# One-core block kernel: GpSimd makes the low part of every third column in the down product

## The chip, the core and the metric

The kernel runs on one core of one Trainium2 chip, as one program. The metric is device time in microseconds, median of the runs shown. TensorE (PE) multiplies; ScalarE (ACT), VectorE (DVE) and GpSimd (POOL) work elementwise; SyncE (SP) issues most loads. GpSimd also issues the indirect DMAs.

## The reference

The reference is a small network of three layers over 256 tokens of width 1024. The first block holds a gated and an attention branch and then a mixture of 16384 experts, two of whose tables (`expert_u`, `expert_v`, 64 MB each) every run reads whole:

```python
def block(xb):                                   # 128 tokens at a time
    q = (xb @ w_query).reshape(PEER_TOKEN_BLOCK, PEER_HEADS, 2, D_KEY // 2)
    s = jnp.einsum('thpc,pkc->thpk', q, sub_keys).astype(jnp.float32)
...
    e = (jnp.take_along_axis(i1, ci // PEER_TOPK, axis=-1) * N_KEYS
         + jnp.take_along_axis(i2, ci % PEER_TOPK, axis=-1))
    g = jax.nn.softmax(sc, axis=-1)
    u = expert_u[e]
    act = jax.nn.gelu(jnp.einsum('td,thkd->thk', xb, u).astype(jnp.float32))
    return jnp.einsum('thk,thkd->td', (g * act).astype(xb.dtype), expert_v[e])
```

Two more layers follow (`hybrid_layer`: two kinds of attention, an output projection, a layer norm). All data is float32.

## The kernel before

A float32 product is made of float32r operands: an operand is a high part (the value, rounded to float32r) and a low part (what is left). The high part is a copy by ScalarE, the low part a subtraction `ring - ringh` by GpSimd or VectorE.

All weights go through one ring of three slots (`ring`, `ringh`, `ringl`, each 3 x 128 x 1024 float32). A unit is one slot's filling, 512 KB, numbered u; its slot is u % 3. For each unit SyncE issues the load when the low part of unit u - 3 is made (`lo_done`), ScalarE makes the high part when the load has landed (`slot_in`) and TensorE is done with unit u - 3 (`unit_used`), then the low part is made (`hi_done` releases it, `lo_done` counts it), then TensorE uses both.

The stages: the first block's products (to about 160 us of the profiled execution), the up product with the 128 columns of `expert_u` (to about 549 us, all low parts by GpSimd: L522 to L527), with top-k selection and gates on VectorE beside it, the down product with the 128 columns of `expert_v` (549 to 878 us), and the two layers. A column n of the down product is unit U_DOWN + n. `down` (L829) uses it in eight pairs of products: 448 columns of HP (low and high part of the 224 tokens' gated activations, `HP[:, part, :]`) against the high part of the weights, and 224 columns against their low part.

The order of the work around the change, each queue in its own order:

- SyncE (L455 to L463): for each column a wait for `lo_done` of the column three before, and its load.
- ScalarE (L1363 to L1378), step n, after TensorE finished column n: `column_high(n + 2)` (HP's high part), then `next_high` (high part of the weights of column n + 3, which waits for its load).
- VectorE (L1817 to L1824), step n: `column_low(n + 2)` (L1779, HP's low part), then `next_low` (L1774, low part of the weights of column n + 3), and in every third step from 26 on `add_gathered` (L1803) with the small product `gate_gathered` (L1787) for the next one.
- GpSimd (L528 to L561): low parts up to column 2, then for the last 32 tokens, which don't go through HP, 32 indirect gathers of 128 rows of `expert_v` (L535, 512 KB each, three buffers) and 32 small ones of their activations (`tail_row`, L549). A gather waits until VectorE has used the buffer (`gath_used`), a tail row until its value is used (`ga_set`). After the down product it makes the low parts of the two layers.
- TensorE (L889 to L916): for each column a wait for `lo_done` and one for HP's low part (`hl_done`), then `down`; two small extra products at columns 122 and 124.

After the last column ScalarE makes the high parts of the next layer's units 0 and 1 inside its last steps and then takes the results out of PSUM (L1388).

## Time and profile before

| | before |
|---|---|
| runs, median (lowest to highest) | 1201.84 us (1200.94 to 1203.69) |
| profiled execution, its own time | 1203.87 us |
| its span | 1202.1 us |
| PE busy | 1178.7 us (98%) |
| DVE busy | 744.2 us (62%) |
| ACT busy | 703.4 us (59%) |
| POOL busy | 723.5 us (60%) |
| loads of `expert_v` into the ring | 128 of 512 KB, 4.5 us to landing in the median |
| bytes moved by DMA | 238.17 MB, 198 GB/s in the mean |

Busy time counts an engine's instructions without its waits and its issuing of DMAs. A stage's own limit is read from stretches of the trace, since the means are over stages with different ones. A landing time is counted from the issue of a DMA to its last byte's semaphore.

### The profile page before, as it was taken

How to read it: one execution, taken by the hardware profiler on the slowest of the kernel's cores; microseconds unless marked ns; L12 is line 12 of the kernel's file. 1: busy time of each engine (PE TensorE's matmuls, PEld its weight loads, DVE VectorE, ACT ScalarE, POOL GpSimd, SP SyncE). 2: the span in 40 equal slices, each digit the busy share in tenths (PEclk: the TensorE clock that was granted, in tenths of full speed). 3: DMA queues.
4: the chain of work that ended last, by engine and by line, in shares of the span. 5: the costliest groups of instructions: out<-in, count | busy, mean ns of one | idle time of the engine just before them, and what ended most of it. 6: DMA issues, size and time to landing. Idle time of an engine off the chain costs nothing.

```text
span 1202.1 us, 24676 instructions
## 1 busy us (share of the span) xinstructions
PE 1178.7 (98%) x8981; PEld 1113.6 (93%) x8981; DVE 744.2 (62%) x1544; ACT 703.4 (59%) x1369; POOL 723.5 (60%) x349
## 2 busy tenths in 40 slices
PE   7999999999999999999999999999999999999997
PEld 6888999999999999999999999999999988899896
DVE  3454049995007778885668877877647745356444
ACT  5586445556558888875555555555564665446554
POOL 7747868888887777774012223332047777677674
PEclk9999999999999999999999999999999999999999
DMA  6735535555554454457668878888565433454442
GB/s 244 265 123 192 177 127 195 202 201 196 199 204 171 168 174 167 161 172 266 219 219 286 283 272 281 282 280 282 192 230 193 141 126 138 142 211 141 140 157 107
DMA packets 67017, 238.17 MB, mean 198 GB/s; under 512 B 8272, under 2 KB 10232, under 8 KB 66560
## 3 DMA queue, kind: packets, MB, share of 16 engines
q1 hardware_dynamic: 57024, 206.14, 49.8%
q0 software_dynamic: 7392, 26.19, 6.5%
q10 hardware_dynamic: 2528, 4.88, 1.1%
q8 instruction: 44, 0.72, 0.2%
q14 instruction: 29, 0.24, 0.1%
HBM read 232.81 MB, written 6.31 MB: 199 GB/s over the span
## 4 chain that ended last, share of the span: by engine, by line
PE 87%; ACT 4%; DVE 3%; DMA 3%; POOL 2%; issue 1%; DVEq 0%; SPq 0%; ACTq 0%
PE W L591 29%; PE W L835 8%; PE A L835 8%; PE A L635 5%; PE A L642 5%; PE A L637 4%; PE A L837 4%; PE W L837 4%; PE A L615 3%; PE A L616 2%; PE A L620 2%; POOL ringl L496 2%; PE W L877 2%; DMA ring<-exp_v 1%; PE A L768 1%
## 5 line engine op out<-in xcount | busy, mean ns | idle before, releaser
L496 POOL TENSOR_TENSOR ringl<-ring,ringh 128x1024 fp32r<-128x1024 f32 x137 | 340.7, 2506 | 134.0 <-ACT ringh L1130 114.5
L526 POOL TENSOR_TENSOR ringl<-ring,ringh 128x1024 fp32r<-128x1024 f32 x126 | 302.0, 2397 | 77.3 <-ACT ringh L1325 42.6
L591 PE MATMUL W<-XTh,ringh 128*128 128x256 f32 x1024 | 287.9, 281 | 0.1
L591 PE MATMUL W<-XTl,ringh 128*128 128x256 f32 x1024 | 283.0, 276 | 0.0
L591 PE MATMUL W<-XTh,ringl 128*128 128x256 f32 x1024 | 282.9, 276 | 0.0
L1130 ACT ACTIVATE ringh<-ring 128x1024 fp32r<-128x1024 f32 x135 | 141.5, 1057 | 118.7 <-PE A L642 49.1
L1325 ACT ACTIVATE ringh<-ring 128x1024 fp32r<-128x1024 f32 x181 | 190.3, 1051 | 26.0 <-DMA ring<-exp_v 22.7
L1774 DVE TENSOR_TENSOR ringl<-ring,ringh 128x1024 fp32r<-128x1024 f32 x127 | 155.6, 1225 | 60.4 <-ACT ringh L1325 60.0
L591 PEld LDWEIGHTS W<-XTh,ringh 128*128 128x128 f32 x1024 | 192.4, 188 | 0.3 <-ACTq L1237 0.3
L591 PEld LDWEIGHTS W<-XTl,ringh 128*128 128x128 f32 x1024 | 192.5, 188 | 0.0
L591 PEld LDWEIGHTS W<-XTh,ringl 128*128 128x128 f32 x1024 | 192.3, 188 | 0.0
L835 PE MATMUL W<-HP,ringh 128*128 128x448 f32 x512 | 168.3, 371 | 1.4 <-DVE HP L1779 1.4
L835 PE MATMUL A<-HP,ringh 128*128 128x448 f32 x512 | 167.8, 370 | 0.7 <-DVE HP L1779 0.7
L635 PE MATMUL A<-XTh,ringh 128*128 128x256 f32 x576 | 138.8, 283 | 2.1 <-DVE XTl L1830 1.5
L837 PE MATMUL A<-HP,ringl 128*128 128x224 f32 x512 | 137.0, 268 | 0.0
L837 PE MATMUL W<-HP,ringl 128*128 128x224 f32 x512 | 137.0, 268 | 0.0
L637 PE MATMUL A<-XTl,ringh 128*128 128x256 f32 x576 | 136.5, 279 | 0.0
L1244 ACT ACTIVATE ringh<-ring 128x1024 fp32r<-128x1024 f32 x74 | 78.7, 1063 | 92.5 <-PE W L591 91.8
L1318 ACT ACTIVATE HP<-H 128x224 fp32r (+1 forms) x128 | 49.8, 390 | 124.5 <-PE A L837 124.0
L535 POOL DMA_INDIRECT H<-exp_v,RB x32 | 33.4, 1045 | 141.1 <-DVE H L1803 140.1
L635 PEld LDWEIGHTS A<-XTh,ringh 128*128 128x128 f32 x576 | 108.5, 188 | 5.3 <-issue 4.5
L637 PEld LDWEIGHTS A<-XTl,ringh 128*128 128x128 f32 x576 | 108.6, 189 | 0.0
(296 smaller groups left out, 2225.6 us busy)
## 6 DMA issues: line engine op xcount, KB each, us to landing
ring<-exp_u SPq DMA_DIRECT2D x128, 512.0 KB, 3.2
ring<-exp_v SPq DMA_DIRECT2D x128, 512.0 KB, 4.5
ring<-w SPq DMA_DIRECT2D x72, 512.0 KB, 3.2
ring<-w_out SPq DMA_DIRECT2D x24, 512.0 KB, 3.2
ring<-w_in SPq DMA_DIRECT2D x20, 512.0 KB, 3.7
ring<-w_query SPq DMA_DIRECT2D x16, 512.0 KB, 3.2
skewed<-scratch POOLq DMA_DIRECT2D x1, 2048.0 KB, 10.6
H<-lng POOLq DMA_DIRECT2D x2, 1024.0 KB, 6.5
```

The costliest lines, as they stand in the source:

```text
L496: pool.tensor_tensor(ringl[:, slot, :], ring[:, slot, :], ringh[:, slot, :].bitcast(F32), ALU.subtract)\
L526: pool.tensor_tensor(ringl[:, slot, :], ring[:, slot, :], ringh[:, slot, :].bitcast(F32), ALU.subtract)\
L591: last = pe.matmul(dst, stationary[a], moving[b], start=start and n == 0, stop=stop and n == 2, skip_group_check=True)
L635: pe.matmul(A8[:, 2 * b0 + m, :], wh[:, kk, f], XTh[:, k, :], start=first and kk == 0 and m % 2 == 0, stop=False, skip_group_check=True)
L637: pe.matmul(A8[:, 2 * b0 + m, :], wh[:, kk, f], XTl[:, k, :], start=False, stop=False, skip_group_check=True)
L642: last = pe.matmul(A8[:, 2 * b0 + m, :], wl[:, kk, f], XTh[:, k, :], start=False, stop=final and kk == 1 and m % 2 == 1, skip_group_check= ...
L835: pe.matmul(DOWN[m][:, 0:2 * TD], ringh[:, slot, f], HP[:, part, 0:2 * TD], start=first, stop=False, skip_group_check=True)
L837: last = pe.matmul(DOWN[m][:, TD:2 * TD], ringl[:, slot, f], HP[:, part, TD:2 * TD], start=False, stop=final, skip_group_check=True)
L1130: act.activation(ringh[:, u % SLOTS, :], ring[:, u % SLOTS, :], ACT.Copy).then_inc(hi_done, 1)
L1244: act.activation(ringh[:, u % SLOTS, :], ring[:, u % SLOTS, :], ACT.Copy).then_inc(hi_done, 1)
L1325: act.activation(ringh[:, slot, :], ring[:, slot, :], ACT.Copy).then_inc(hi_done, 1)
L1774: dve.tensor_tensor(ringl[:, slot, :], ring[:, slot, :], ringh[:, slot, :].bitcast(F32), ALU.subtract)\
```

## The change

GpSimd makes the low part of the weights of columns 5, 8, ... 125 (41 of them), counted by a semaphore of its own, `pool_lo`; VectorE makes the others and leaves these out. TensorE and SyncE wait on `pool_lo` for these columns and on a smaller count of `lo_done` for the others. SyncE's first six loads and TensorE's columns 2 to 7 are written out ahead of their loops. On GpSimd the tail rows and gathers from the fourth on follow a low part each: the gather g behind column 20 + 3g. In VectorE's step 125 a wait for all of `pool_lo` and an increment of `lo_done` by 41 restore the count for what follows.

```diff
@@ -188,6 +188,24 @@
     return TD if j == AMID - 1 else 4 * min(FIRST_AMID + j + 2, QUADS)
 
 
+def by_pool(n):
+
+    return 5 <= n < NK and n % 3 == 2
+
+
+POOL_LOWS = sum(by_pool(n) for n in range(NK))
+
+
+def pool_lows_to(n):
+
+    return sum(by_pool(m) for m in range(n + 1))
+
+
+def vector_count(n):
+
+    return U_DOWN + n + 1 - pool_lows_to(n)
+
+
 def added_after(col):
 
     k, r = divmod(col - FIRST_ADDED, 3)
@@ -384,7 +402,7 @@
         keys_done, keys_act, keys_dve = sem("keys_done"), sem("keys_act"), sem("keys_dve")
         gmax_ready, gexp_done, pick_ready, pickT_done, pickT_ready = (sem(n) for n in (
             "gmax_ready", "gexp_done", "pick_ready", "pickT_done", "pickT_ready"))
-        u_gelu = sem("u_gelu")
+        u_gelu, pool_lo = sem("u_gelu"), sem("pool_lo")
         hot_ready, gate_done, gate_act, gate_dve = sem("hot_ready"), sem("gate_done"), sem("gate_act"), sem("gate_dve")
         hot_act, hot_abs = sem("hot_act"), sem("hot_abs")
         col_done = sem("col_done")
@@ -452,16 +470,23 @@
             for col in range(NK // SLOTS * SLOTS, NK):
                 load(exp_u[col])
 
-            with sp.Fori(0, NK // SLOTS) as i:
+            for col in range(2 * SLOTS):
+                load(exp_v[:, col, :])
+            with sp.Fori(2, NK // SLOTS) as i:
                 for s in range(SLOTS):
                     slot = (U_DOWN + s) % SLOTS
-                    sp.wait_ge(lo_done, SLOTS * i + (U_DOWN + s - SLOTS + 1))
+                    if s == SLOTS - 1:
+                        sp.wait_ge(pool_lo, i - 1)
+                    else:
+                        sp.wait_ge(lo_done, 2 * i + (U_DOWN + s))
                     sp.dma_start(ring[:, slot, :], exp_v[:, bass.ds(SLOTS * i + s, 1), :].rearrange("p a n -> p (a n)"))\
                         .then_inc(slot_in[slot], 16)
-            unit[0] = U_DOWN + NK // SLOTS * SLOTS
             for col in range(NK // SLOTS * SLOTS, NK):
-                load(exp_v[:, col, :])
+                sp.wait_ge(lo_done, vector_count(col - SLOTS))
+                slot = (U_DOWN + col) % SLOTS
+                sp.dma_start(ring[:, slot, :], exp_v[:, col, :]).then_inc(slot_in[slot], 16)
             unit[0] = U_LAYER
+            sp.wait_ge(pool_lo, POOL_LOWS)
             for layer in range(LAYERS):
                 for j in range(4):
                     load(w2[layer, 0, j if layer else FIRST_CHUNKS[2 * j] // 2])
@@ -552,9 +577,15 @@
 
             for g in range(GATHER_SLOTS):
                 tail_row(g)
-            for g in range(GATHER_SLOTS, GATHERS):
-                tail_row(g)
-                gather(g)
+            for k in range(POOL_LOWS):
+                u = U_DOWN + 5 + 3 * k
+                pool.wait_ge(hi_done, u + 1)
+                pool.tensor_tensor(ringl[:, u % SLOTS, :], ring[:, u % SLOTS, :], ringh[:, u % SLOTS, :].bitcast(F32),
+                                   ALU.subtract).then_inc(pool_lo, 1)
+                g = k - 5
+                if GATHER_SLOTS <= g < GATHERS:
+                    tail_row(g)
+                    gather(g)
 
             pool.wait_ge(unit_used, U_LAYER)
             pool.dma_start(FG, rows[:, 1024:2048]).then_inc(ln_in, 16)
@@ -892,13 +923,27 @@
             pe.wait_ge(lo_done, U_DOWN + 2)
             pe.wait_ge(hl_done, 2)
             down((U_DOWN + 1) % SLOTS, 1)
-            with pe.Fori(0, DOWN_TURNS) as i:
+
+            def low_ready(n):
+                if by_pool(n):
+                    pe.wait_ge(pool_lo, pool_lows_to(n))
+                else:
+                    pe.wait_ge(lo_done, vector_count(n))
+
+            for n in range(2, 8):
+                low_ready(n)
+                pe.wait_ge(hl_done, n + 1)
+                down((U_DOWN + n) % SLOTS, n % 2)
+            with pe.Fori(1, DOWN_TURNS) as i:
                 for n in range(2, 8):
-                    pe.wait_ge(lo_done, 6 * i + (U_DOWN + n + 1))
+                    if n % 3 == 2:
+                        pe.wait_ge(pool_lo, 2 * i + n // 3)
+                    else:
+                        pe.wait_ge(lo_done, 4 * i + (U_DOWN + n + 1 - (n - 3) // 3))
                     pe.wait_ge(hl_done, 6 * i + (n + 1))
                     down((U_DOWN + n) % SLOTS, n % 2)
             for n in range(6 * DOWN_TURNS + 2, NK):
-                pe.wait_ge(lo_done, U_DOWN + n + 1)
+                low_ready(n)
                 pe.wait_ge(hl_done, n + 1)
                 down((U_DOWN + n) % SLOTS, n % 2, final=n == NK - 1)
                 if n == TURN_AT:
@@ -1818,7 +1863,10 @@
                 u = U_DOWN + n + SLOTS
                 if n + 2 < NK:
                     column_low(n + 2, n % 2)
-                if u < U_LAYER + 1:
+                if u == U_LAYER:
+                    dve.wait_ge(pool_lo, POOL_LOWS)
+                    dve.nop().then_inc(lo_done, POOL_LOWS)
+                if u < U_LAYER + 1 and not by_pool(n + SLOTS):
                     next_low(u + 1, u % SLOTS)
                 if added_after(n) is not None:
                     add_gathered(added_after(n))
```

Two places of the order, in rows of instructions (line, operation, out<-in, size). GpSimd's queue where it passes from the up product's last low parts to the gathers (L535; in the change L560) and tail rows (L549; in the change L574), before:

```order
L496 TENSOR_TENSOR ringl<-ring,ringh 128x1024 x5
L535 DMA H<-exp_v,RB 128x1024 x3
L549 DMA RB<-tail_h,RB 128x32 x4
L535 DMA H<-exp_v,RB 128x1024
L549 DMA RB<-tail_h,RB 128x32
L535 DMA H<-exp_v,RB 128x1024
```

The same place in the change (L583 is the new low part):

```order
L521 TENSOR_TENSOR ringl<-ring,ringh 128x1024 x5
L560 DMA H<-exp_v,RB 128x1024 x3
L574 DMA RB<-tail_h,RB 128x32 x3
L583 TENSOR_TENSOR ringl<-ring,ringh 128x1024 x9
L574 DMA RB<-tail_h,RB 128x32
L560 DMA H<-exp_v,RB 128x1024
L583 TENSOR_TENSOR ringl<-ring,ringh 128x1024
L574 DMA RB<-tail_h,RB 128x32
L560 DMA H<-exp_v,RB 128x1024
```

Nine low parts now stand ahead of the fourth tail row, and from there on one ahead of each tail row and gather.

VectorE's queue in the middle of the down product, from one addition of a gathered row (L1803) to the next, before:

```order
L1803 SCALAR_TENSOR_TENSOR H<-H,RB 128x1024
L1787 SCALAR_TENSOR_TENSOR RB<-RB 128x32
L1779 TENSOR_TENSOR HP<-H,HP 128x224
L1774 TENSOR_TENSOR ringl<-ring,ringh 128x1024
L1779 TENSOR_TENSOR HP<-H,HP 128x224
L1774 TENSOR_TENSOR ringl<-ring,ringh 128x1024
L1779 TENSOR_TENSOR HP<-H,HP 128x224
L1774 TENSOR_TENSOR ringl<-ring,ringh 128x1024
L1803 SCALAR_TENSOR_TENSOR H<-H,RB 128x1024
```

In the change (the same operations at L1848, L1832, L1824 and L1819):

```order
L1848 SCALAR_TENSOR_TENSOR H<-H,RB 128x1024
L1832 SCALAR_TENSOR_TENSOR RB<-RB 128x32
L1824 TENSOR_TENSOR HP<-H,HP 128x224
L1819 TENSOR_TENSOR ringl<-ring,ringh 128x1024
L1824 TENSOR_TENSOR HP<-H,HP 128x224
L1819 TENSOR_TENSOR ringl<-ring,ringh 128x1024
L1824 TENSOR_TENSOR HP<-H,HP 128x224
L1848 SCALAR_TENSOR_TENSOR H<-H,RB 128x1024
```

The third low part, the one just ahead of the addition, is gone, so the addition follows HP's low part directly.

## Rows read from the trace of the kernel before

**Rows 1.** The page: busy time, share and instructions of each engine.

```profile
PE 1178.7 (98%) x8981; PEld 1113.6 (93%) x8981; DVE 744.2 (62%) x1544; ACT 703.4 (59%) x1369; POOL 723.5 (60%) x349
```

**Rows 2.** Stretches: length, busy PE, PEld, DVE, ACT, POOL, granted clock, DMA share, GB/s.

```profile
549.00:555.00 6.00, 6.00 (x39) 5.73 (x39) 2.19 (x4) 2.76 (x5) 4.75 (x3) 1.00 0.94 332
...
572.00:616.00 44.00, 44.00 (x283) 42.07 (x282) 28.58 (x36) 23.35 (x36) 0.00 (x0) 1.00 0.66 213
...
640.00:700.00 60.00, 60.00 (x385) 57.37 (x384) 47.03 (x72) 32.52 (x49) 15.93 (x16) 1.00 0.82 281
```

**Rows 3.** Who waited for HP's low part, 549 to 860 us: us, times.

```profile
  PEld W L835: 2.4, 4
...
  PE W L835: 1.4, 3
```

**Rows 4.** Timelines of the quiet stretch near 600 us (start, us, what): PE, ACT, DVE, SP.

```profile
600.15 0.37 PE L835 MATMUL W<-HP,ringh 128*128 128x448 f32 x1
...
600.52 0.39 ACT L1318 ACTIVATE HP<-H 128x224 fp32r x1 [1.16 <-PE A L837]
600.82 1.04 ACT L1325 ACTIVATE ringh<-ring 128x1024 fp32r<-128x1024 f32 x1
...
608.03 0.39 ACT L1318 ACTIVATE HP<-H 128x224 fp32r x1 [1.17 <-PE A L837]
...
600.94 0.39 DVE L1779 TENSOR_TENSOR HP<-H,HP 128x224 fp32r<-128x224 f32 x1 [0.32 <-ACT HP L1318]
601.89 1.23 DVE L1774 TENSOR_TENSOR ringl<-ring,ringh 128x1024 fp32r<-128x1024 f32 x1 [0.55 <-ACT ringh L1325]
...
603.33 0.33 SPq L459 DMA_DIRECT2D ring<-exp_v  x1
```

**Rows 5.** Landing of the ring's loads, 572 to 616 us and 640 to 820 us.

```profile
DMA to landing us min/median/max: 4.1/4.2/4.7
...
DMA to landing us min/median/max: 3.4/4.7/6.9
```

**Rows 6.** The chain of waits near the start of the down product.

```profile
554.57 7.54 DMA ring<-exp_v
...
562.20 1.07 ACT ringh L1325
...
564.87 0.47 PE W L835
```

**Rows 7.** Groups of instructions (busy us, mean ns of one): the page; the down product, 549 to 884 us.

```profile
L526 POOL TENSOR_TENSOR ringl<-ring,ringh 128x1024 fp32r<-128x1024 f32 x126 | 302.0, 2397 | 77.3 <-ACT ringh L1325 42.6
...
L1803 DVE SCALAR_TENSOR_TENSOR H<-H,RB 128x1024 f32<-128x1024 f32 x31 | 39.6, 1278 | 0.0
L1787 DVE SCALAR_TENSOR_TENSOR RB<-RB 128x32 f32<-128x32 f32 x32 | 7.8, 245 | 0.0
```

**Rows 8.** Timelines of DVE and POOL in the second layer.

```profile
1103.58 1.76 DVE L1935 SCALAR_TENSOR_TENSOR H<-H 128x1536 f32<-128x1536 f32 x1 [0.28 <-ACT H L1464]
1105.83 3.38 DVE L1935 SCALAR_TENSOR_TENSOR H<-H 128x1536 f32<-128x1536 f32 x1 [0.50 <-ACT H L1464]
...
1104.50 9.29 POOL L496 TENSOR_TENSOR ringl<-ring,ringh 128x1024 fp32r<-128x1024 f32 x3 [1.35 <-ACT ringh L1130]
```

**Rows 9.** Timelines at the start of the stage: POOL, PE.

```profile
559.27 0.94 POOL L549 DMA_INDIRECT RB<-tail_h,RB  x1 [0.30 <-issue]
...
561.43 0.37 PE L835 MATMUL W<-HP,ringh 128*128 128x448 f32 x1
```

**Rows 10.** The end of the stage: timelines of DVE and SP, landing, chain of waits.

```profile
873.15 0.39 DVE L1779 TENSOR_TENSOR HP<-H,HP 128x224 fp32r<-128x224 f32 x1 [2.12 <-ACT HP L1318]
...
862.78 12.91 SPq L431 DMA_DIRECT2D ring<-w  x4
...
DMA to landing us min/median/max: 3.2/3.2/3.2
...
876.25 1.08 ACT H L1388 x4
```

## The prediction

> **What bounds the kernel now.** I read the page first, then the busy time by stretch, then the timelines of one quiet and one crowded stretch, then the waits. The page says that TensorE is busy for 98% of the span and VectorE for 62% [rows 1]; the stretches say that inside the down product (about 549 to 878 us) TensorE has no idle time worth naming: 44.00 of 44 us before the gathers begin, 60.00 of 60 us beside them, at a granted clock of 1.00 [rows 2]. So the stage is 128 columns at TensorE's own pace, and taking work off VectorE can give back only TensorE's few waits: 2.4 us and 1.4 us behind HP's low part, VectorE's other product per column [rows 3]. That is all that can be won here. The question is what the slower engine does to the ring.
>
> **The ring as a cycle.** A slot goes round in this way: ScalarE makes the high part, an engine makes the low part, SyncE issues the next load into the slot, the load lands, ScalarE makes the next high part. In the quiet stretch ScalarE copies HP at 600.52 and, three columns later, at 608.03: 7.51 us for the three columns that a slot has [rows 4]. The slot's own way round: high part at 600.82, low part 601.89 to 603.12, next load issued at 603.33, which is 2.51 us; landing 4.2 us in the median of the quiet stretch [rows 5]; from landing to the high part 0.09 us (554.57 + 7.54 = 562.11, high part at 562.20) [rows 6]. Together 6.80 us against 7.51: 0.7 us of slack, no more. Beside the gathers the median landing is 4.7 us [rows 5] and the slack is already used up at times; VectorE's spare time is not what is scarce.
>
> **The change, part by part.**
>
> *Low part of every third column to GpSimd.* Columns 5, 8, ... 125: 41 of them. VectorE loses 41 x 1.23 = 50 us of work [rows 4], GpSimd gets 41 x 2.40 = 98 us (2397 ns in the mean of the up product, whose tile has the same shape) [rows 7]. VectorE's share is worth nothing by itself, as TensorE doesn't wait for it beyond those few us [rows 3]. But the low part lies inside the slot's cycle, between the high part and the next load, and there the price is 2.40 - 1.23 = 1.17 us. The cycle of this one slot becomes 2.51 + 1.17 + 0.09 + landing = 3.77 us + landing. With 4.2 us that is 7.97 against 7.51: 0.46 us over for every three columns. The other two slots keep their cycle, but TensorE takes the columns in order and waits with them.
>
> *The landing beside the gathers.* GpSimd now issues a tail row and a gather right behind its low part (29 of them, for columns 29 to 113). SyncE's load into the slot is issued about 0.2 us after the low part; the gather comes after a tail row of 0.94 us and two gaps of 0.3 us [rows 9], so some 1.5 us after the low part, and most of the load is ahead of it. I therefore take 4.3 us, near the quiet 4.2; the ends are 3.4 us (the shortest beside the gathers) and 5.0 us, a little above their median [rows 5]. The cycle is 8.07, 0.56 us over. The Trainium skill (DMA: Bandwidth & Descriptors, section Issuing engines are not separate DMA queues) says that DMAs of all issuing engines run on the same 16 DMA engines and interleave. By that the gather would take its part of the load's landing too, whoever issued first; the two medians agree with it in general [rows 5], and no row shows this pairing; with 4.7 us the sum below would be 12 us more.
>
> Cycles from one such column to the next: 40, of which 29 have a gather. 29 x 0.56 = 16.2 us, 11 x 0.46 = 5.1 us.
>
> *Start of the stage.* GpSimd is busy with three gathers and three tail rows until 559.27 + 0.94 = 560.21 [rows 9]. The low part of column 5 then ends at 562.65; TensorE began that column at 561.43 [rows 9] and would wait 1.2 us. It waited anyway at the next one, until 564.87 [rows 6], for the load that took 7.54 us; one column (2.5 us) after 562.7 is 565.2, so 0.3 us are left. The load into column 5's slot, for column 8, goes out at 562.9, lands after 4.4 us (between the two medians of the landings [rows 5]) at 567.3, and its low part is there at 570.8, where TensorE comes to it two columns after 565.2, at 570.2. That is 0.6 us more, 0.9 us in all, between 0 and 1.5.
>
> *End of the stage.* The count of `lo_done` lags by the 41 low parts that GpSimd made until VectorE adds them, in its step 125, behind HP's low part at 873.15 + 0.39 = 873.54 [rows 10]. SyncE's first load of the next layer needs that count. Before, the four first went out one by one between 862.78 and 875.69 [rows 10]; now the first three go out together near 873.6, 0.33 us apart. One such load lands in 3.2 us, at 876.8; the second has to follow it at the pace of 332 GB/s that the busiest stretch shows [rows 2], 1.6 us later. ScalarE does both high parts before it takes the result out of PSUM: the second from 878.5 to 879.5, where it began to take results out at 876.25, and there the chain of waits passes [rows 10]. That is 3.2 us, between 2.6 (both land together) and 4.9 (the second takes 5 us, as beside gathers).
>
> *Edits that cost nothing.* TensorE's waits are as many as before, one for each column on one of two semaphores; unrolling its first turn adds instructions but no matmul. SyncE's six loads written out wait for the same low parts. Behind its wait for GpSimd stand the loads of the two other slots, and the next of them becomes due only with VectorE's low part one column later (2.5 us), which is past GpSimd's extra 1.17 us. Behind GpSimd's wait for a high part stand only its tail rows and gathers. The gathers are tied to columns 29 to 113 in place of VectorE's last use; their rows are needed six columns (15 us) later, against 6.9 us for the longest landing of a load of that size [rows 5], so this cover holds also if it shrinks by a column.
>
> *Back from waits of before.* TensorE's waits of 2.4 and 1.4 us [rows 3] came from late loads and vanish inside a longer cycle in part: 2 us back, between 0 and 3.8.
>
> Sum: 16.2 + 5.1 + 0.9 + 3.2 - 2 = 23.4 us. The profiled execution took 1203.87 us (span 1202.1), which gives 1227; it lay 2 us above the median of the runs, 1201.84, and that gives **1225 us**.
>
> **Rivals.**
>
> *The engines keep each other out.* In the second layer GpSimd makes low parts beside a VectorE product with two operands in SBUF. That product takes 1.76 us when it starts first and 3.38 us when GpSimd runs already; GpSimd's three low parts take 9.29 us, where 3 x 2.40 is 7.2 [rows 8]. One waits for the other to end. All of VectorE's work in the down product has two such operands. After a column with a gather, VectorE goes from HP's low part (ends 601.33 on the clock of rows 4) into the 1.28 us addition [rows 7], to 602.6; GpSimd's column is ready at 601.9, waits, and runs from 602.6 to 605.0. Then come VectorE's small product of 0.25 us [rows 7] and HP's next low part, 0.39 us, to 605.65; TensorE wants it two columns after 600.15 [rows 4], at 605.16. So 0.5 us late for each gather: 29 x 0.5 + 0.9 + 3.2 - 2 = 16.6 us, **1218 us**, if the landings shrink below 3.7 us and the slot's cycle doesn't bind. In my forecast it lies within the wait for the slot and adds nothing. This is the rule of the Trainium skill (SBUF — State Buffer, section Who interferes with whom): GpSimd and a VectorE instruction with two SBUF inputs take a shared port as a lock, and whoever comes second waits for the whole instruction. The rows of the second layer agree. Against it as the only bound: the medians lie at 4.2 and 4.7 us, over the 3.7 us that it needs [rows 5].
>
> *Heavier landings.* With 4.7 to 5.0 us for the load beside its gather the cycle is 8.47 to 8.77: 29 x 0.96 to 1.26 = 28 to 37 us, in all 35 to 44 us, **1237 to 1246 us**.
>
> *The slot has room.* Loads of the slot now follow the one before them after about 3.7 us in place of 2.5; with 3.7 us or less to land the cycle fits into 7.51, and if VectorE's operations also slip beside GpSimd's, only start and end are left: 0.9 + 3.2 - 2 = 2 us, **1204 us**.
>
> *Faster.* The same with one step more: landings at 3.7 us or below also free ScalarE, VectorE saves 1.23 us in three columns and HP's low part is never late, and the three loads at the end land within 2.6 us or beside something slower. Then TensorE's 3.8 us come back whole: **1198 us**. The landing decides, at 3.7 us. Against it stands the quiet median of 4.2.
>
> That the change doesn't do what it says I give no chance: the order shows low parts between GpSimd's gathers, and two of VectorE's where there were three.
>
> **Chances.** Slot's cycle (1225) 0.61; lock alone (1218) 0.20; heavier landings (1241) 0.10; room in the slot (1204) 0.05; faster (1198) 0.04. A change of 0.2%, 2.4 us, is about what can be told from none here. Slower by more: 0.61 + 0.20 + 0.10 = 0.91; same 0.05; faster 0.04. The range leaves out the last two and the ends of the heavy case: from 1210 (the lock with half its lateness, 0.25 us: 7 + 2 = 9 us) to 1245.
>
> **What would show it.** In the profile after: TensorE's busy share in the down product falls from 100% to some 93%; three columns take 8.0 to 8.1 us; ScalarE waits for the exp_v loads far more than before, and for the slot with GpSimd's low part above all; TensorE's waits name GpSimd's ringl or the HP product behind it. If its waits name HP alone and ScalarE doesn't wait for loads, the lock was it. If three columns take 7.5 us, the cycle was mis-sized at the landing. The first result should be taken out of PSUM 5.9 us after HP's last low part ends, where it is 2.7 us now (873.54 to 876.25) [rows 10]; if not, the end was covered.

## The result, and the profile after

The changed kernel takes 1224.49 us in the median of 4 runs (1221.6 to 1229.72), the kernel before 1202.37 beside it: ratio 1.0179, 95% interval 1.0147 to 1.0211. It is slower by 22 us, and the forecast was 1225. The profiled execution took 1225.24 us (span 1223.4). Some executions of several kernels here are 11 to 18 us longer than the others; the two that were profiled (of the changed kernel without most gathers and of the kernel with only the gathers' place, below) begin the down product at 560.5 and 562.1 us in place of 547 to 549, so waits are compared within the stage, from its own columns.

The page's busy row answers to [rows 1]: VectorE lost 41 low parts and is busy for longer, not shorter.

```profile
PE 1188.2 (97%) x8981; PEld 1115.5 (91%) x8981; DVE 765.4 (63%) x1503; ACT 704.0 (58%) x1369; POOL 835.8 (68%) x390
```

The stretches of the down product answer to [rows 2] (the columns are the same).

```profile
572.00:616.00 44.00, 44.00 (x283) 42.04 (x282) 24.82 (x30) 24.40 (x36) 14.41 (x6) 1.00 0.65 212
640.00:700.00 60.00, 57.16 (x356) 52.96 (x354) 51.00 (x61) 31.12 (x45) 35.80 (x22) 1.00 0.77 258
700.00:760.00 60.00, 57.47 (x353) 52.57 (x352) 50.66 (x60) 29.92 (x44) 39.07 (x23) 1.00 0.78 261
760.00:820.00 60.00, 57.68 (x349) 53.47 (x349) 47.70 (x57) 29.60 (x44) 37.51 (x23) 0.97 0.74 253
```

The quiet stretch lost nothing: 283 matmuls in 44 us, as before. Beside the gathers 356 matmuls pass in 60 us where 385 did. From the starts of TensorE's columns, less its own 2.506 us for each, the waits can be added up by part of the stage:

| part of the program | before | after | more | forecast |
|---|---|---|---|---|
| start, columns 2 to 8 | 1.13 | 1.68 | 0.55 | 0.9 |
| quiet, columns 9 to 27 | 0.01 | 0.01 | 0.0 | 3.7 |
| gathers, columns 28 to 116 | 1.37 | 18.35 | 17.0 | 16.2 less the 2 given back |
| columns 117 to 127, less the two small extra products | 0.07 | 0.42 | 0.35 | 1.4 |
| from the last matmul of the stage to the program's end | 324.4 | 329.3 | 4.9 | 3.2 |
| sum | | | 22.8 | 23.4 |

The forecast's 5.1 us for the 11 rounds without a gather stand in two rows here: 8 of these rounds lie ahead of the gathers and 3 behind them.

The profiled executions differ by 21.4 us, since the stage of after happened to begin 1.5 us earlier.

Beside the gathers the waits fall very unequally on the columns. Of the 18.35 us, the columns that follow GpSimd's (6, 9, 12, ...; VectorE makes their low part) take 11.73, those after them 3.68, and GpSimd's own only 2.95. The waits of the stage and its end (549 to 905 us: who waited for whom, us, times, longest) say through what:

```profile
ACT ringh L1370 <- DMA ring<-exp_v: 50.7, 43, 3.7
...
PEld W L866 <- DVE HP L1824: 16.0, 30, 2.0
...
PE W L866 <- DVE HP L1824: 10.1, 12, 1.8
```

ScalarE waits 50.7 us for loads, where it was 22.7, and TensorE waits behind HP's low part 16.0 and 10.1 us for the 2.4 and 1.4 of [rows 3]. Both things that the prediction set against each other, the late load and the late VectorE, are there.

The ring's instructions with the landings of its loads, in the quiet stretch:

```profile
L583 POOL TENSOR_TENSOR ringl<-ring,ringh x6: 2398/2402/2405, 573.6 to 611.0; 128x1024 fp32r<-128x1024 f32 x6
...
DMA to landing us min/median/max: 3.3/4.0/4.7
```

and beside the gathers, 640 to 840 us:

```profile
L583 POOL TENSOR_TENSOR ringl<-ring,ringh x25: 2394/2840/3363, 642.0 to 838.7; 128x1024 fp32r<-128x1024 f32 x25
...
DMA to landing us min/median/max: 3.4/4.2/7.4
```

The medians hide different populations. By slot, the load behind GpSimd's low part lands in 3.4 us in the quiet stretch and 3.66 beside the gathers; the next one, into the slot of the columns that wait most, in 4.47 and 5.41, up to 7.42. The landing lines above leave out the third slot, of whose landings the trace lacks a few; by what it holds of them its loads land in 4.3 and 5.3 us. The slot that got the slower engine has its loads sooner, and those behind it pay. One gather shows it (timelines of POOL, DVE, ACT and SP: start, us, what, and the idle time before with its releaser):

```profile
654.74 1.21 DVE L1819 TENSOR_TENSOR ringl<-ring,ringh 128x1024 fp32r<-128x1024 f32 x1
...
655.95 1.12 POOL L560 DMA_INDIRECT H<-exp_v,RB  x1 [0.31 <-issue]
656.16 0.33 SPq L482 DMA_DIRECT2D ring<-exp_v  x1
...
659.35 2.76 POOL L583 TENSOR_TENSOR ringl<-ring,ringh 128x1024 fp32r<-128x1024 f32 x1 [2.27 <-ACT ringh L1370]
659.77 2.39 DVE L1832 SCALAR_TENSOR_TENSOR RB<-RB 128x32 f32<-128x32 f32 x1
...
662.09 0.38 DVE L1824 TENSOR_TENSOR HP<-H,HP 128x224 fp32r<-128x224 f32 x1
662.26 1.04 POOL L574 DMA_INDIRECT RB<-tail_h,RB  x1 [0.15 <-DVE RB L1832]
663.60 1.06 ACT L1370 ACTIVATE ringh<-ring 128x1024 fp32r<-128x1024 f32 x1 [2.84 <-DMA ring<-exp_v]
663.61 0.95 POOL L560 DMA_INDIRECT H<-exp_v,RB  x1 [0.30 <-issue]
```

The reader is to see two things. ScalarE waits 2.84 us, to 663.60, for a load that VectorE's low part had let go at 655.95 (654.74 + 1.21), the moment at which the gather went out: its issue stands 0.2 us behind, at 656.16, and it is the longest of all, 7.42 us on its way. And VectorE's small gate product takes 2.39 us, where it took 245 ns [rows 7]: it stands until GpSimd's low part is over, and HP's low part waits behind it. VectorE's groups of 640 to 820 us (busy us, mean ns of one, idle before) have it in the means:

```profile
L1832 DVE SCALAR_TENSOR_TENSOR RB<-RB 128x32 f32<-128x32 f32 x22 | 37.5, 1706 | 0.0
L1848 DVE SCALAR_TENSOR_TENSOR H<-H,RB 128x1024 f32<-128x1024 f32 x22 | 36.7, 1667 | 0.0
L1824 DVE TENSOR_TENSOR HP<-H,HP 128x224 fp32r<-128x224 f32 x66 | 30.4, 460 | 6.2 <-ACT HP L1363 6.0
```

The gate product is at 1706 ns for 245, the addition at 1667 for 1278 [rows 7], HP's low part at 460 for 390.

The end (timelines of DVE, SP, ACT and PE; then one row of the chain) answers to [rows 10]:

```profile
889.56 0.39 DVE L1824 TENSOR_TENSOR HP<-H,HP 128x224 fp32r<-128x224 f32 x1 [2.12 <-ACT HP L1363]
889.67 6.02 SPq L449 DMA_DIRECT2D ring<-w  x4
...
893.02 1.06 ACT L1370 ACTIVATE ringh<-ring 128x1024 fp32r<-128x1024 f32 x1 [3.49 <-DMA ring<-w]
...
894.32 1.06 ACT L1370 ACTIVATE ringh<-ring 128x1024 fp32r<-128x1024 f32 x1 [0.25 <-DMA ring<-w]
...
895.29 1.08 ACT L1433 ACTIVATE H<-A 128x224 f32<-128x224 f32 x4
...
898.19 0.36 PE L666 MATMUL A<-XTh,ringh 128*128 128x256 f32 x1 [4.08 <-DVE XTl L1878]
```

```profile
890.05 4.17 DMA ring<-w
```

The first result leaves PSUM at 895.29, 5.3 us after HP's last low part ends (889.95); it was 2.7. TensorE stands for 4.08 us, and its clock then falls:

```profile
894.00:899.00 5.00, 0.92 (x9) 0.84 (x8) 4.50 (x11) 4.75 (x15) 1.14 (x2) 1.00 0.75 246
899.00:903.00 4.00, 4.00 (x24) 4.00 (x23) 3.74 (x8) 2.46 (x5) 0.00 (x0) 0.57 0.77 317
```

A granted clock of 0.57 over these 4 us means 3.4 us at half clock, 1.2 GHz, which is 1.7 us of work lost, and the prediction had no term for it.

### The profile page after: what moved, and what is told of

Its sections match the earlier page's. It is cut to its first block, busy times and chain, and to the rows that moved or that the text cites. A ratio compares the mean times of both kernels' runs of the same rounds, so it can differ in the third digit from the quotient of the medians.

```text
span 1223.4 us, 24648 instructions
## 1 busy us (share of the span) xinstructions
PE 1188.2 (97%) x8981; PEld 1115.5 (91%) x8981; DVE 765.4 (63%) x1503; ACT 704.0 (58%) x1369; POOL 835.8 (68%) x390
## 4 chain that ended last, share of the span: by engine, by line
PE 74%; DMA 10%; DVE 8%; ACT 4%; POOL 2%; issue 2%; SPq 0%; DVEq 0%; ACTq 0%
PE W L622 29%; DMA ring<-exp_v 9%; PE A L666 5%; PE A L673 5%; PE A L668 5%; PE W L866 4%; PE A L866 3%; PE A L646 3%; DVE ringl L1819 3%; PE A L647 2%; PE A L651 2%; PE W L908 2%; POOL ringl L521 2%; PE A L868 2%; PE W L868 2%
## 5 line engine op out<-in xcount | busy, mean ns | idle before, releaser
L521 POOL TENSOR_TENSOR ringl<-ring,ringh 128x1024 fp32r<-128x1024 f32 x137 | 340.7, 2507 | 137.8 <-ACT ringh L1175 115.7
L551 POOL TENSOR_TENSOR ringl<-ring,ringh 128x1024 fp32r<-128x1024 f32 x126 | 302.1, 2398 | 76.8 <-ACT ringh L1370 42.5
L1370 ACT ACTIVATE ringh<-ring 128x1024 fp32r<-128x1024 f32 x181 | 190.7, 1054 | 57.5 <-DMA ring<-exp_v 50.7
L583 POOL TENSOR_TENSOR ringl<-ring,ringh 128x1024 fp32r<-128x1024 f32 x41 | 109.4, 2669 | 130.9 <-ACT ringh L1370 130.9
L866 PE MATMUL W<-HP,ringh 128*128 128x448 f32 x512 | 172.6, 380 | 10.3 <-DVE HP L1824 10.1
L1819 DVE TENSOR_TENSOR ringl<-ring,ringh 128x1024 fp32r<-128x1024 f32 x86 | 105.1, 1222 | 44.4 <-ACT ringh L1370 44.3
L866 PEld LDWEIGHTS W<-HP,ringh 128*128 128x128 f32 x512 | 96.3, 188 | 26.0 <-DVE HP L1824 16.0
```

What stands on the lines that cost most here:

```text
L521: pool.tensor_tensor(ringl[:, slot, :], ring[:, slot, :], ringh[:, slot, :].bitcast(F32), ALU.subtract)\
L551: pool.tensor_tensor(ringl[:, slot, :], ring[:, slot, :], ringh[:, slot, :].bitcast(F32), ALU.subtract)\
L583: pool.tensor_tensor(ringl[:, u % SLOTS, :], ring[:, u % SLOTS, :], ringh[:, u % SLOTS, :].bitcast(F32), ALU.subtract).then_inc(pool_lo, 1)
L866: pe.matmul(DOWN[m][:, 0:2 * TD], ringh[:, slot, f], HP[:, part, 0:2 * TD], start=first, stop=False, skip_group_check=True)
L1370: act.activation(ringh[:, slot, :], ring[:, slot, :], ACT.Copy).then_inc(hi_done, 1)
L1819: dve.tensor_tensor(ringl[:, slot, :], ring[:, slot, :], ringh[:, slot, :].bitcast(F32), ALU.subtract)\
```

## The experiments

Theories at the outset. **Slot's cycle**, as in the prediction: the 1.17 us more of GpSimd's low part in the slot's round. **Port**: VectorE and GpSimd keep each other out. **Loads**: the load of the next column, now nearer behind the other load and the gather, lands late. A fourth came up on the way, with the swap below: **order**, that the tail row now goes out ahead of the gather.

### The end undone

```diff
+                    if layer == 0 and j < SLOTS:
+                        if j:
+                            sp.wait_ge(end_lo, j)
+                        slot = unit[0] % SLOTS
+                        sp.dma_start(ring[:, slot, :], w2[0, 0, FIRST_CHUNKS[2 * j] // 2]).then_inc(slot_in[slot], 16)
...
-            def next_low(unit, slot):
+            def next_low(unit, slot, done=lo_done):
...
-                    .then_inc(lo_done, 1)
+                    .then_inc(done, 1)
```

SyncE's first three loads of the next layer each follow the low part of their own slot, counted by a further semaphore.

> The change with one part undone: the first three loads of the next layer wait for the low parts that they need (pool_lo for column 125, a semaphore end_lo for columns 126 and 127), and no longer for the corrected count of lo_done. Theory 1 (the lag of lo_done makes the end of the down product longer, and TensorE's half clock behind it is a consequence of its idle time there): 4.9 us of the 22 come back, about 1219.5 us; the first result leaves PSUM near the end of the last column again, and TensorE's granted clock stays at 1.00 there. Rival (those 4.9 us are the granted clock's and come back by chance alone, or the end is covered by other waits of the next layer): less than 1.5 us come back.

Measured: 1221.52 us (1216.39 to 1232.42), ratio 1.0177 (1.0115 to 1.024). From the stage's last matmul to the end 326.3 us, against 329.3 and, before, 324.4. The stretches at that place:

```profile
890.00:900.00 10.00, 8.55 (x67) 8.15 (x67) 8.22 (x18) 8.18 (x20) 1.14 (x2) 1.00 0.58 205
900.00:905.00 5.00, 5.00 (x47) 5.00 (x46) 2.90 (x5) 4.28 (x11) 4.76 (x3) 1.00 0.58 195
```

TensorE stands 1.45 us, not 4.08, and the clock stays at 1.00. The first result leaves PSUM 2.7 us after HP's low part again. So the late loads cost 3.0 us here, the halved clock among them. The other 1.9 lie within what executions differ by: the kernels of this document without the late loads take 323.2 to 327.6 us for this stretch, the five with them 329.3 to 332.6. In those five TensorE stands 4.07 to 4.80 us and its clock falls to half for 3.4 or 6.8 us; in all the others it stands 1.45 us and the clock stays at 1.00. Beside the swap below the same edit takes 6.2 us off the stretch (331.6 to 325.4). The whole time by itself tells nothing here, as the two intervals overlap.

### VectorE's addition two columns later, the gather three

```diff
-FIRST_ADDED = 26
+FIRST_ADDED = 28
...
-                g = k - 5
+                g = k - 6
```

> The change with the additions of the gathered rows two columns later, so that VectorE makes them, and the small product behind them, in a step in which GpSimd makes no low part; each gather keeps its place behind GpSimd's low part. Theory of the port (VectorE and GpSimd keep each other out, and that is what TensorE waits for beside the gathers): the small product falls from 2.4 us to 0.25 us, GpSimd's low part from 2.84 to 2.40 us in the median, and most of the 17 us beside the gathers come back: 1208 to 1213 us. Theory of the loads (the load that is issued behind the gather lands late): only the waits at GpSimd's own columns go, about 3 us: 1220 to 1223 us, and that load's median landing stays over 5.2 us.

`g = k - 6` puts each gather behind the low part after the one it followed, three columns on.

Measured: 1242.3 us, ratio 1.036 (1.0315 to 1.0406): 23.2 us of waits beside the gathers, now at columns 7, 10, 13, ... (17.2). Both theories missed. The group of HP's low part, 640 to 820 us:

```profile
L1824 DVE TENSOR_TENSOR HP<-H,HP 128x224 fp32r<-128x224 f32 x63 | 43.9, 703 | 24.8 <-ACT HP L1363 24.8
```

Its mean is 703 ns, where it takes 390: the exclusion moved in good part from the gate product (722 ns in the mean, for 1706) onto the one product that TensorE waits for. VectorE is kept out for less time in all than in the changed kernel, and it costs more: what is kept out matters here.

### Tail row and gather behind VectorE's next low part

```diff
                 if GATHER_SLOTS <= g < GATHERS:
+                    pool.wait_ge(lo_done, vector_count(5 + 3 * k + 1))
                     tail_row(g)
                     gather(g)
```

> The change with a wait on GpSimd: tail row and gather are issued only after VectorE's low part of the next column, so that the gather comes behind the load that it was ahead of. Theory of the loads: this load (columns 3, 6, 9, ...) lands in 4.0 to 4.6 us again in place of 5.4, TensorE's waits at those columns fall from 11.7 us to under 5 us, the next load takes some of the delay over, and 5 to 9 us come back in all: 1215 to 1220 us. Theory of the port: the VectorE products meet GpSimd's low parts as before, so nothing changes within 3 us: 1222 to 1227 us.

Measured: 1232.03 us, ratio 1.0239 (1.0212 to 1.0267). The loads did as the loads theory says: the columns after GpSimd's wait 3.0 us for 11.7, their loads land in 4.65 us (longest 4.94). But the gather now meets the load after that, which lands in 5.62 (longest 7.61), and GpSimd's own columns wait 15.6. VectorE is also kept out of the addition for longer (mean 1278 before, 1667 in the changed kernel); what each of the two is worth was not separated:

```profile
L1849 DVE SCALAR_TENSOR_TENSOR H<-H,RB 128x1024 f32<-128x1024 f32 x22 | 43.2, 1962 | 0.0
```

The load that follows a gather is late here too, though it is for another slot.

### The latency alone, without the port

```diff
...
+                if k:
+                    pool.wait_ge(pool_lo, k)
+                pool.memset(XTl[:, :, :].bitcast(F32), 0.0)
+                pool.wait_ge(lo_done, u + 1)
+                pool.memset(XTh[:, 0:3, :].bitcast(F32), 0.0).then_inc(pool_lo, 1)
...
```

On the kernel before: VectorE makes every low part, but for each third column SyncE and TensorE wait for 2.55 us of writing on GpSimd (1814 and 740 ns), with the gathers placed as in the change.

> The kernel before, in which VectorE makes all low parts; TensorE and SyncE wait at every third column for GpSimd, which there writes zeros into two buffers that the down product leaves idle (some 2.4 us, an estimate from the 0.20 us for 128 elements and 0.10 us for one at the program's start), and issues tail rows and gathers behind it as in the change. So the order and the lateness of loads and gathers are those of the change, but GpSimd reads nothing from SBUF. Theory of the loads: 10 to 17 us of the change's loss beside the gathers are there: 1212 to 1219 us. Theory of the port: without a second reader nothing is kept out, and the time lies within 4 us of the kernel before: 1200 to 1206 us. VectorE's 245 ns product tells whether it is kept out.

Measured: 1214.37 us, ratio 1.0093 (1.0073 to 1.0113), 11.5 us of waits beside the gathers. GpSimd only writes here, and VectorE is not kept out, as its group of 640 to 820 us shows:

```profile
L1832 DVE SCALAR_TENSOR_TENSOR RB<-RB 128x32 f32<-128x32 f32 x23 | 5.7, 247 | 0.0
```

So 11.5 us come without the port. With it the same stage had 18.35 us in the changed kernel (1.7 of them a spell at half clock, 3.4 us, beside one long wait) and 14.45 in the one with the end undone, whose edit does not touch this stretch. By these single executions the port is worth some 3 to 7 us in this arrangement; the spread of 3.9 between the two with the port says how rough that is.

### Without most gathers

```diff
-    return k if r == 0 and 0 <= k < GATHERS else None
+    return k if r == 0 and 0 <= k < GATHER_SLOTS else None
...
```

The same in the kernel before and in the changed one; 29 tail rows, gathers and additions are left out.

> The kernel before with only the first 3 of the 32 gathers; left out are the other 29, with their tail rows and additions, so the part of the last tokens that those gathers bring is missing from the output. It is the base for the next run. Both theories: within 2 us of the kernel before (it has 1.4 us of waits beside the gathers to lose), so 1199 to 1202 us.

> The changed kernel with the same 29 gathers, tail rows and additions left out, GpSimd's low parts kept. Theory now (the loss of the down product needs the gathers: the load behind GpSimd's low part finds room, the load after the gather does not, and the shared port shuts VectorE out only where its work is dense): against the run before it only the start, 0.5 us, and the end, 4.9 us, are left: +5 us, 1205 us, and the stretch of the gathers runs at 2.51 us a column. The recorded prediction's own quiet cycle (0.46 us over for every three columns, 40 times): +18 in the down product and +3 at its end, 1222 us.

Measured: 1200.98 us (ratio 0.9984, 0.9969 to 0.9998) and 1207.8 (1.0041, 1.0026 to 1.0056), so 6.8 us between them, where 5 were expected: 6.3 of them lie behind the stage's last matmul (330.2 us for 323.9) and 0.5 at its start. Waits in the stretch of the gathers: 0.06 and 0.24 us. The quiet cycle of the prediction, 0.46 us for every three columns, is not there. A stretch and the ring of the second, 640 to 840 us:

```profile
640.00:700.00 60.00, 60.00 (x384) 57.15 (x383) 37.04 (x43) 32.19 (x48) 19.77 (x9) 1.00 0.64 209
...
L583 POOL TENSOR_TENSOR ringl<-ring,ringh x27: 2398/2400/2855, 639.3 to 835.0; 128x1024 fp32r<-128x1024 f32 x27
...
DMA to landing us min/median/max: 3.3/3.7/4.8
```

By slot: 3.42 us for the load behind GpSimd's low part, 4.26 for the next; in the first kernel all three land in 4.20 to 4.27. The load behind GpSimd's low part is issued 3.71 us after the load before it, where it was 2.57, and lands sooner. In the kernel of the latency alone and its counterpart below with the gather first, where VectorE makes all low parts, that load is issued 3.8 us after the one before it in the quiet stretch and lands in 3.4 to 3.6 us there as well, so it is the later issue and not the engine. Of the 1.17 us of the slower engine 0.85 come back in the landing, and the slot's slack of 0.7 holds the rest.

### The gather ahead of the tail row

```diff
-                    tail_row(g)
                     gather(g)
+                    tail_row(g)
```

> The changed kernel with each gather ahead of its tail row on GpSimd, so that the gather goes out 1.2 us earlier, nearly beside the load of GpSimd's own slot and further ahead of the next column's load. Loads theory: the landing of the next load (median 5.4 us, longest 7.4) falls to about 5.0, that of GpSimd's own slot rises from 3.7 to about 4.5, and the 11.7 us that TensorE waits at the next columns fall by half: 1218 us. Port theory (the 18 us come from VectorE being kept out during GpSimd's low part): nothing moves, 1224 us.

Measured: 1213.02 us (1212.67 to 1213.7), ratio 1.0077 (1.0051 to 1.0102). Two lines in the other order give back half of the loss: waits beside the gathers 4.23 us for 18.35, more than the loads theory expected, and the load of GpSimd's own slot did not get later (3.52 us). The next load lands in 5.05 us for 5.41 in the median, much as expected; its longest fell from 7.42 to 6.13. Between the gather's issue and that load's lie 1.9 us, where the median was 1.2. A stretch, and VectorE's group of 640 to 820 us:

```profile
640.00:700.00 60.00, 60.00 (x378) 56.22 (x377) 53.66 (x63) 33.07 (x48) 39.69 (x24) 1.00 0.77 274
...
L1832 DVE SCALAR_TENSOR_TENSOR RB<-RB 128x32 f32<-128x32 f32 x24 | 57.3, 2389 | 0.0
```

The gate product takes 2389 ns every time, and the addition and HP's low part are free again (1278 and 385 ns): VectorE is kept out as long as ever, and loses little by it. Why the order should do so much is seen in GpSimd's timeline of the kernel before:

```profile
660.18 1.02 POOL L535 DMA_INDIRECT H<-exp_v,RB  x1 [5.15 <-DVE H L1803]
661.51 0.95 POOL L549 DMA_INDIRECT RB<-tail_h,RB  x1 [0.31 <-issue]
```

There the code has the tail row ahead of its gather too, but what lets the gather go is VectorE's addition, and the next tail row, free already, follows it by 1.33 us. In the change both stand behind GpSimd's low part and go out as written, tail row first (662.26 and 663.61 above). The change turned the order round without a line that says so.

### Only the gathers' place, tail row first

```diff
             for k in range(POOL_LOWS):
...
+                pool.memset(XTl[:, :, :].bitcast(F32), 0.0)
+                pool.wait_ge(lo_done, u + 1)
+                pool.memset(XTh[:, 0:3, :].bitcast(F32), 0.0).then_inc(pool_lo, 1)
```

The kernel of the latency alone, less the waits of SyncE and TensorE.

> The kernel before, VectorE making every low part and SyncE and TensorE waiting for it as before; only the place of the gathers is the change's: each stands behind 2.55 us of writing on GpSimd that reads nothing and that nobody waits for, tied to every third column. The run with the same writing, for which SyncE and TensorE did wait (as for GpSimd's low part), took 12 us more than the kernel before. If the gather's later place alone delays the next column's load: most of that, 1209 to 1213 us. If it takes the late load of GpSimd's own slot as well (which comes to lie 1.2 us nearer to the next load): within 4 us of before, 1202 to 1206 us.

Measured: 1207.34 us (1203.78 to 1225.78), ratio 1.0048 (1.0023 to 1.0073), 6.6 us of waits beside the gathers in the profiled execution, which is the longest of the 11. Between the two expectations: the place, with the tail row first, costs 5.2 us more than before's 1.37.

### The fourth corner, and both mends together

The kernel of the latency alone, and the one with the end undone, each with the two lines in the other order.

> The kernel in which GpSimd only writes for 2.55 us where it made the low part (VectorE makes all of them, SyncE and TensorE wait for GpSimd as in the change), now with each gather ahead of its tail row. It is the fourth corner of a square: with the tail row first, 18.4 us of waits beside the gathers with the shared port and 11.5 without; with the gather first, 4.2 with the port. If the order of gather and load is the cause and the port only makes that order worse: 1 to 4 us without the port, 1205 to 1208 us (its stage end is 2.5 us dearer than before's). If the gather's place and the port are two separate costs (7 us for the port in either order, and so the 4.2 all port): 0, 1204 us. If late words of GpSimd are what costs, whatever the order: 8 to 11 us, 1212 to 1215 us.

> The changed kernel with both mends: each gather ahead of its tail row, and SyncE's first loads of the next layer let go by the low parts that they really follow. The mends lie in different stretches, so they should add: 11 to 14 us in the stage and 3 us at its end below the changed kernel, 1209 to 1211 us; still above the kernel before, by what is left: 0.5 to 0.8 us at the start, about 3 us beside the gathers, 2 us at the end.

Measured: the first 1214.19 us, ratio 1.0103 (1.0021 to 1.0185), with 4.0 us of waits beside the gathers. Its four runs took 1206.51, 1207.8, 1220.58 and 1225.16 us, so the median alone would fit the last of the three expectations; the profiled run is the one of 1206.51, and its 4.0 us are what the order as the cause gives, not the 8 to 11 of late words. The second 1210.48 (1207.15 to 1225.6), within the 1209 to 1211 expected, ratio 1.0048 (1.0004 to 1.0092), with 5.0 us, and 325.4 from the stage's end. With the gather first the port makes no difference that one execution of each can show (4.2 and 5.0 with it, 4.0 without); with the tail row first it makes 3 to 7. No version beat the kernel before, and there is little to win: TensorE waits 3.8 us in all behind HP's low part there [rows 3].

### The order by itself

On the kernel before, one line, shown here; and on the kernel with only the gathers' place, the two lines in the other order.

```diff
             for g in range(GATHER_SLOTS, GATHERS):
+                pool.wait_ge(gath_used, g - GATHER_SLOTS + 1)
                 tail_row(g)
```

> The kernel before with one wait more: GpSimd issues the tail row not 1.33 us behind the gather before it but together with the next gather and ahead of it, as in the change. Nothing else moves: no low part on GpSimd, the gather goes out about 1.35 us later against the addition. If the order of the two indirect transfers and the 1.35 us are what delays loads: 2 to 6 us more beside the gathers (of the 5.2 us that the gathers' whole new place took in the run with writing that nobody waits for), 1204 to 1208 us. If that place costs only because the gather stands 2.5 us of GpSimd work later: within 1.5 us of the kernel before, 1201 to 1204 us.

> The kernel with the gathers behind 2.55 us of GpSimd writing that nobody waits for, with each gather now ahead of its tail row. It is the counterpart of the run before it. If the order and the 1.35 us are the cause: the 6.6 us beside the gathers fall to 1 to 3 us, 1201 to 1204 us. If the 2.5 us of GpSimd work ahead of the gather are the cause: 4 to 7 us stay, 1205 to 1208 us.

Measured: 1206.73 us, ratio 1.0043 (1.0017 to 1.0068), 4.5 us of waits beside the gathers; and 1201.61, ratio 0.9999 (0.9985 to 1.0012), 1.1 us. A stretch of each:

```profile
640.00:700.00 60.00, 58.97 (x377) 56.08 (x376) 46.56 (x72) 32.66 (x48) 17.00 (x16) 1.00 0.81 279
```

```profile
640.00:700.00 60.00, 60.00 (x385) 57.31 (x384) 48.39 (x72) 32.75 (x49) 35.96 (x33) 1.00 0.81 281
```

GpSimd's timeline of the first:

```profile
659.17 1.02 POOL L549 DMA_INDIRECT RB<-tail_h,RB  x1 [4.96 <-DVE RB L1788]
660.50 1.66 POOL L535 DMA_INDIRECT H<-exp_v,RB  x1 [0.31 <-issue]
```

and the landings, 640 to 840 us, of the first and of the kernel before:

```profile
RB<-tail_h,RB POOLq DMA_INDIRECT x26, 3.5
H<-exp_v,RB POOLq DMA_INDIRECT x26, 5.9
```

```profile
H<-exp_v,RB POOLq DMA_INDIRECT x26, 5.2
RB<-tail_h,RB POOLq DMA_INDIRECT x25, 5.3
```

So the order, with the 1.33 us that come with it, costs 3 us in a kernel with nothing else changed, and 2.5 us of GpSimd's writing ahead of the gather costs nothing when the order is right. All of them side by side; the place is the median time from the start of column 28 + 3k on TensorE to the gather that is issued next, the landings those of 640 to 840 us:

| kernel | first out | gather's place | gather lands in | waits beside gathers |
|---|---|---|---|---|
| before | gather | 1.92 | 5.2 | 1.37 |
| gathers' place | gather | 1.92 | 4.9 | 1.10 |
| latency | gather | 1.93 | 5.2 | 3.98 |
| change | gather | 2.27 | 4.9 | 4.23 |
| before | tail row | 3.25 | 5.9 | 4.50 |
| gathers' place | tail row | 3.25 | 5.8 | 6.56 |
| latency | tail row | 3.43 | 6.0 | 11.53 |
| change | tail row | 3.62 | 6.0 | 18.35 |

In the last row the landing is that of all three gather buffers; the view of this trace leaves one out and has 6.8. GpSimd's low part by itself moves the gather by 0.35 us; the tail row ahead of it moves it by 1.33. Whether it is these 1.33 us or the tail row's own transfer in front that makes the loads late was not tried apart: an indirect transfer occupies GpSimd for about a microsecond, so one can't be had without the other here.

## Why the prediction was right in its sum and wrong in its steps

The time came out at 1224.5 for 1225, with every row of the table at the top off by something, and misses of opposite sign: that the sum met is luck. The slot's cycle was to carry 21.3 of the 23.4 us, and it carries none in the quiet stretch.

**The slot's cycle.** The step that failed is the landing: 4.2 us in the quiet stretch and 4.3 beside the gathers for the load behind GpSimd's low part. It is 3.4 and 3.66. With 3.77 + 3.4 = 7.2 us the slot's round fits into 7.51, so the quiet term of 5.1 us measures 0.0 ahead of the gathers and at most 0.35 behind them, and the slot that the prediction named above all others waits 2.95 of 18.35 us. The rival "the slot has room" had the mechanism, with 5 in 100, and stopped there: it didn't ask what becomes of the loads behind it.

**The gathers.** 17.0 us for the 14.2 of the forecast (16.2 less the 2 given back, which didn't come back), from another cause. The prediction used the tail row that stands ahead of the gather as a buffer for its own slot, and did not see from the timeline of before that there the gather goes first. With that order restored, the changed kernel has 2.9 us here.

**The port.** The prediction gave it 0.5 us for each gather, hidden within the wait for the slot. VectorE is kept out as forecast (2.39 us for 0.25). The Trainium skill (SBUF — State Buffer, section Who interferes with whom) puts this down to a port that GpSimd and a VectorE instruction with two SBUF inputs hold in turn; the traces agree, as with GpSimd writing only the same product takes 247 ns. What it costs depends on slack: some 3 to 7 us on top of late loads, none that shows with the loads on time. It was neither hidden nor a bound of its own.

**The loads' shared engines.** The prediction weighed a rule of the Trainium skill (DMA: Bandwidth & Descriptors, section Issuing engines are not separate DMA queues): transfers of all issuing engines interleave on the same DMA engines. The traces agree, but the loads that pay are those issued after the gather (5.4 and 5.3 us), not the one issued before it (3.66), for which the prediction had costed it.

**Start.** 0.55 us for 0.9, within its bounds, in other pieces: column 5 waits 1.6 us where 1.2 was forecast, and column 8 doesn't wait where 0.6 was. VectorE's and GpSimd's timelines show the port in column 5, where the prediction had not looked for it: HP's low part takes 3.17 us, until GpSimd's is over, though it is recorded as starting 0.54 us ahead of it.

```profile
558.23 3.17 DVE L1824 TENSOR_TENSOR HP<-H,HP 128x224 fp32r<-128x224 f32 x1 [2.11 <-ACT HP L1363]
...
558.77 2.38 POOL L583 TENSOR_TENSOR ringl<-ring,ringh 128x1024 fp32r<-128x1024 f32 x1
```

**End.** 4.9 us for 3.2. The upper bound of 4.9 does not follow from its own terms: a second load of 5 us from 873.9, and ScalarE's high part behind it, end at 880.1, 3.8 us after 876.25. The delay of the first result is 2.6 us (5.3 for 2.7, where 5.9 was forecast), and the mechanism holds, since the edit that undoes it brings the 2.7 back. What is above it is mostly the halved clock after 4.08 us without a matmul, 1.7 us, which no term of the prediction held; over the five kernels with the late loads this end varies by 3.3 us, so its size is known only roughly.

**Signs to look for.** TensorE's share beside the gathers is 95 to 96%, for 93% forecast; three columns take 8.14 us there (7.52 + 18.35 x 3 / 89), for 8.0 to 8.1. The size was met and the slot was not. In the quiet stretch three columns take 7.52, the sign that it gave for a cycle mis-sized at the landing. "If its waits name HP alone and ScalarE doesn't wait for loads, the lock was it": TensorE's waits do name HP almost alone, but ScalarE waits for loads as well, a pair that the list did not provide for.

## What to carry to other kernels

When transfers are moved behind other work on an engine, compare the order in which they really went out, from the timeline, not the order of the lines: a wait may have let them go the other way round, and here swapping two lines gave back half of the 22 us. When one slot of a ring gets slower, follow the next load too: the slow slot's own load can gain by coming later, and its neighbours, now bunched behind it and a gather, can lose more. What an exclusion costs depends on the slack around it: the same one was worth some 3 to 7 us where loads were late and nothing that shows where they came in time.

## What was not expected of the hardware

- Where no gather runs, a ring load of 512 KB lands in 3.4 us when it is issued 3.7 us after the one before it, and in 4.2 in the even rhythm of the kernel before, one every 2.5 us.
- With a small indirect transfer issued ahead of it and not behind it, and so 1.33 us later, a large one lands in 5.9 us for 5.2 in otherwise the same kernel; the small one itself lands sooner (3.5 us for 5.3).
- The granted clock fell to half, 1.2 GHz, for 3.4 us after TensorE had stood 4.08 us at the end of the stage; beside a stand of 1.45 us at the same place it stayed at 1.00.
